# Another order for the output projection's last eight groups, with half of one tile's copies on VectorE

**Profiler page.** How to read it: one execution, slowest core, us unless ns; L and a number is a source line. 1 busy time by engine, 2 the same in 40 slices (tenths; PEclk the granted TensorE clock), 3 DMA queues, 4 the chain that set the end, 5 groups by cost and what they waited for, 6 DMA issues and landing times.

```text
span 1886.7 us, 24395 instructions
## 1 busy us (share of the span) xinstructions
PE 1801.9 (96%) x10038; PEld 1088.6 (58%) x10038; DVE 1011.6 (54%) x1654; ACT 634.5 (34%) x1052; POOL 383.7 (20%) x302
## 2 busy tenths in 40 slices
PE   6999999999999999999899999899999999999997
PEld 4778888888888888888533333333333333333332
DVE  7456655665553555434645545454454545454457
ACT  6323332333243655112232332323233232323234
POOL 0335333433333334543100000000000000000001
PEclk9999999999999999999899999999999999999998
DMA  8222222322232214627799999999999999999998
GB/s 280 77 68 68 68 68 68 84 53 67 68 98 68 67 52 164 200 97 268 280 393 428 426 426 427 426 427 427 426 427 426 427 426 426 427 426 426 426 426 336
DMA packets 147792, 503.30 MB, mean 267 GB/s; under 512 B 16696, under 2 KB 107064, under 8 KB 118880
## 3 DMA queue, kind: packets, MB, share of 16 engines
q1 hardware_dynamic: 142736, 492.67, 66.3%
q0 software_dynamic: 4944, 9.05, 1.3%
HBM read 496.84 MB, written 13.76 MB: 271 GB/s over the span
## 4 chain that ended last, share of the span: by engine, by line
PE 72%; DMA 22%; DVE 4%; ACT 1%; issue 1%; SPq 0%; POOLq 0%; POOL 0%; DVEq 0%; ACTq 0%
DMA ring<-in_w_up 21%; PE bank L2427 17%; PE bank L1993 12%; PE bank L1994 11%; PE bank L1995 11%; PE bank L2436 4%; PE bank L2400 4%; PE bank L2130 2%; PE bank L2135 1%; PE bank L2209 1%; PE bank L2456 1%; PE bank L2220 1%; PE bank L2230 1%; DVE bns L1288 1%; DVE half L1383 1%
## 5 line engine op out<-in xcount | busy, mean ns | idle before, releaser
L2427 PE MATMUL bank<-ring,xbT 128*64 128x512 f32 x2048 | 469.4, 601 | 34.7 <-DMA ring<-in_w_up 29.7
L772 POOL TENSOR_TENSOR wlo<-raw,whi 128x512 fp32r<-128x512 f32 x232 | 321.9, 1419 | 461.4 <-ACT whi L904 328.3
L1827 DVE TENSOR_TENSOR r<-r,bank 128x512 f32<-128x512 f32 x464 | 287.3, 680 | 178.4 <-PE bank L2400 178.4
L2427 PEld LDWEIGHTS bank<-ring,xbT 128*64 128x64 f32 x2048 | 145.6, 137 | 310.8 <-issue 308.9
L1993 PE MATMUL bank<-hTh,wlo 128*128 128x512 f32 x704 | 295.1, 419 | 0.5 <-DVE hTl L1313 0.4
L1994 PE MATMUL bank<-hTl,whi 128*128 128x512 f32 x704 | 276.3, 392 | 0.0
L1995 PE MATMUL bank<-hTh,whi 128*128 128x512 f32 x704 | 276.2, 392 | 0.0
L2436 PE MATMUL bank<-ring,hidT 128*64 128x512 f32 x976 | 216.3, 595 | 0.5 <-ACT hidT L1184 0.5
L820 POOL DMA_INDIRECT xb<-h_scr,idx_tok x32 | 33.8, 1056 | 837.2 <-PE bank L2412 827.6
L1832 DVE TENSOR_TENSOR yhl<-yw,yhl 64x512 fp32r<-64x512 f32 x120 | 82.7, 689 | 207.8 <-ACT yhl L1206 205.0
L1204 ACT ACTIVATE yw<-bank,wts_all 64x512 f32<-64x512 f32 x120 | 81.8, 681 | 233.4 <-PE bank L2436 231.1
(11 more groups left out here) (357 smaller groups left out, 1993.4 us busy)
## 6 DMA issues: line engine op xcount, KB each, us to landing
ring<-in_w_down SPq DMA_DIRECT2D x61, 2048.0 KB, 24.5
ring<-in_w_gate SPq DMA_DIRECT2D x59, 2048.0 KB, 25.8
ring<-in_w_up SPq DMA_DIRECT2D x59, 2048.0 KB, 21.4
raw<-in_w_in SPq DMA_DIRECT2D x44, 1024.0 KB, 5.6
raw<-in_w_o SPq DMA_DIRECT2D x16, 1024.0 KB, 5.1
ring<-in_w_gate SPq DMA_DIRECT2D x10, 1024.0 KB, 11.6
ring<-in_w_up SPq DMA_DIRECT2D x10, 1024.0 KB, 9.8
xt<-in_x SPq DMA_DIRECT2D x4, 1024.0 KB, 8.9
```

Source lines behind the costliest of these rows:

```text
L772: i = pool.tensor_tensor(wlo[sl][:, part, :], raw[sl][:, :].rearrange("p (k n) -> p k n", k=KD)[:, part, :], whi[sl][:, part, :].bitcast(F ...
L1827: dve.tensor_tensor(v, v, comb_bank(q, tt)[:, :], ALU.add).then_inc(comb_done, 1)
L2427: i = mm(GU[SLOTS * h:SLOTS * (h + 1), :], xT_[:, k, :], w[:, at_ * F:(at_ + 1) * F], start=k == 0, stop=k == KD - 1)
```

**Starting point.**

| What | Value |
|---|---|
| measured time, median of 3 | 1887.29 us |
| the profiled execution: time, span | 1888.29 us, 1886.7 us |
| TensorE busy | 1801.9 us (96%) |
| VectorE busy | 1011.6 us (54%) |
| share of the chain that ended last: TensorE, DMA, VectorE | 72%, 22%, 4% |
| VectorE, one operation that reads a 128x512 bank (L1827, mean) | 680 ns |
| DMA share of 16 engines, 885 to 890, 910 to 915, 915 to 920 us | 1.01, 1.00, 0.23 |
| granted TensorE clock, 915 to 920, 920 to 930, 935 to 940 us | 0.71, 0.50, 1.00 |
| four row stores (L682): issued, time to landing min, median, max | 900.4 to 909.3 us; 3.2, 10.2, 11.7 us |

**Computes.**

```python
mix = concat([o_a, o_b]) @ w_o                    # output projection, 512x2048 by 2048x2048
h = layer_norm(ALPHA * h + mix, ln1_g, ln1_b)     # over each token's 2048 values
glog = h @ w_route_group                          # 4 group logits
elog = h @ w_route_expert                         # 32 expert logits, the chosen group's 8 are kept
# top-2 experts of each token; each expert's tokens go through
# silu(x @ w_gate[e]) * (x @ w_up[e]) @ w_down[e], weighted and summed
h = layer_norm(ALPHA * h + ffn, ln2_g, ln2_b)
```

**Modification.** The last eight groups (strip 3, `kg_` 2 and 3) were done as tiles 0 to 3 of group 2, then tiles 0 to 3 of group 3. Now it is tiles 0, 1, 2 of group 2, tiles 0, 1 of group 3, tile 3 of group 2, and tiles 2, 3 of group 3. The copies of the fourth tile's third and fourth turned bank go from ScalarE to VectorE, with a semaphore of their own. VectorE's copies stand behind the copy of `bw` and ahead of the scaling of tiles 1 and 2.

```diff
@@ ScalarE
-            h1T_out(3, range(4))
+            h1T_out(3, range(2))
@@ VectorE
             dve.tensor_copy(bw[:, 1, :], B1[:, 0:GROUPS + E]).then_inc(bw_step, 1)
+            for b in (2, 3):
+                dve.wait_ge(h1T_ps, 4 * 3 + b + 1)
+                dve.tensor_copy(h1T[:, 4 * b:4 * b + 4, 3 * P:4 * P],
+                                [BS, BO][b - 2][:, :].rearrange("p (k n) -> p k n", k=4)).then_inc(h1T_last, 1)
             for t in (1, 2):
                 dve.wait_ge(l1_inv, t + 1)
                 dve.wait_ge(h1T_ps, 4 * t + 4)
@@ TensorE
             for nt in range(1, 4):
-                for kg_ in range(4):
+                for kg_ in range(4 if nt < 3 else 2):
                     o_tiles(nt, kg_, range(TT))
+            o_tiles(3, 2, (0, 1, 2))
+            o_tiles(3, 3, (0, 1))
+            o_tiles(3, 2, (3,))
+            o_tiles(3, 3, (2, 3))
@@ TensorE, router(t)
                 for k in range(KD):
-                    if k % 4 == 0:
+                    if k % 4 == 0 and t == 3 and k >= 8:
+                        pe.wait_ge(h1T_last, k // 4 - 1)
+                    elif k % 4 == 0:
                         pe.wait_ge(h1T_done, 4 * t + k // 4 + 1)
```

More of the change, by code:

```diff
@@ L406, in build @@
         bw_step = sem("bw_step")
-        h1T_ps = sem("h1T_ps"); h1T_done = sem("h1T_done"); logits = sem("logits")
+        h1T_ps = sem("h1T_ps"); h1T_done = sem("h1T_done"); h1T_last = sem("h1T_last"); logits = sem("logits")
         lgT_done = sem("lgT_done")
```

**Forecast.** The end of the output projection and the routing behind it were taken to bound the kernel, any lengthening going through to the end. 1887.3 us plus 2.1 us for the copies gave 1889.4 us (+0.11%), range 1887.2 to 1891.3.

**Effect.** The kernel needs nearly the same time, 0.25% more.

The kernel after takes 1891.84 us (median of 12 runs, 1890.92 to 1894.82), the kernel before 1887.34 us (median of 12, 1886.14 to 1889.07). The ratio is 1.0025, with a 95% interval of 1.0017 to 1.0032: 4.5 us slower. The profiled execution after took 1891.51 us, with a span of 1889.9 us.

What follows compares the result with a forecast made beforehand.

Steps and rivals of the forecast that it cites:

- The row stores land near 915.9 us before the change and by 921 us after it, hidden behind a gather at 922.2 us: Row stores queued behind the ring loads: landing moves from near 915.9 to by 921 us and should just stay hidden.
- Four ring loads start 5.4 us later: Side effect at the projection's end: 4 MB of ring loads start 5.4 us later, with the row stores behind them.
- The new order removes no wait of TensorE: From the projection's end TensorE runs without a gap; the new order frees VectorE about 2.8 us sooner after tile 3.
- The last weight remainder: Side effect in the projection's end: ready at 878.99 us, now wanted at about 879.8, so it should just stay hidden.
- ScalarE gains nothing from two copies fewer: ScalarE still waits for tile 2's router at about 907.1 us, so its 2 us scaling of tile 3 stays put.
- The two copies make the routing's second half 2.1 us late: VectorE's copies, 0.68 us each, delay the scaling to 908.3 us; the routing's second half starts about 2.1 us late.
- The sum: Whole kernel: 1887.3 us plus the copies' 2.1 us gives 1889.4 us, +0.11%; nothing added for the stores.
- late stores together with a longer half clock: Strongest way to over 0.2% slower: both together cost 2 us more, 1891.5 us; chance of slower 0.12.
- The stores' part: In the way to a slower kernel: the delayed ring loads push the row stores past 922 us.
- The clock's part: In the way to a slower kernel: the longer pause keeps TensorE at the half clock (0.50 at 920 to 930) longer.

**Why the prediction was wrong.**

The main cause of the 4.5 us is that the normed rows reach memory late. The new order finishes the fourth tile's third group two groups later; that group releases four ring loads of 1 MB; the DMA engines idle for 6 us (share 0.02 from 882 to 888 us) and push the four row stores behind them back. The last store landed 29.9 us after TensorE began to turn the tiles instead of 25.7, and the first gather, which reads those rows, went from 26.6 to 30.8. With the new order alone, all copies back on ScalarE, the kernel was still 3.75 us slower (ratio 1.0021, 1.0012 to 1.0031). With the whole change but two of the ring loads behind the stores, it was only 1.98 us slower, and without the copies as well 0.25 us (1.0003, 0.9994 to 1.0012). Moving those two loads was worth 3.50 us where the copies were back on ScalarE.

Step by step:

- **The row stores land near 915.9 us before the change and by 921 us after it, hidden behind a gather at 922.2 us. This step failed, and it decided the time.** 915.9 us is where the DMA share fell from 0.99, not where the last store landed. Behind it lies a tail of share 0.10, and the store issued at 909.3 with 9.9 us to landing was there at 919.2. The gather starts 0.92 or 0.93 us behind the last landing wherever the stores are the later condition, and at 920.12 it did so before the change already. So the stores had nothing to spare, where the prediction took 4.2 us (920.12 - 915.9); every microsecond that they came later was lost. Two readings ahead of the prediction pointed away from this. The profile named VectorE's `tok_all` operation as the releaser of the gather, which waits for the stores and for `idx_tok`, the operation that writes its indices, and not for `tok_all`. And the 3.2, 10.2 and 11.7 us given ahead of the prediction as the stores' time to landing mix in four gathers that read the same memory; the four stores alone took 9.9 to 11.7 us, median 10.6. The Trainium skill, "DMA: Bandwidth & Descriptors", in "Why a DMA increments its semaphore by 16 and not by 1", says that the engines of one transfer finish independently and that only the full count means that all data has landed. The trace agrees: for the 3.3 us ahead of the last landing the mean share is 0.10, and the gather still waits.
- **Four ring loads start 5.4 us later.** Right: against the start of turning they moved by 5.45 us (from 10.70 ahead of it to 5.25). The stores moved by 4.2 us.
- **The new order removes no wait of TensorE.** Right. The fourth tile was turned 9.4 us after the first began, before and after. With the order alone VectorE came to the scaling of tiles 1 and 2 only 1.1 us earlier, not 2.8, and then idled 2.10 us for the logits instead of 0.95. The last weight remainder came in time too: TensorE has no idle time in the projection's end.
- **ScalarE gains nothing from two copies fewer.** Right: it scaled the fourth tile 13.81 us after the start of turning in both kernels (907.29 - 893.48 and 906.29 - 892.48).
- **The two copies make the routing's second half 2.1 us late.** The mechanism was right and the size too small: 2.64 us. The first half began 2.70 us late where 3.0 had been forecast. But that half grew by 0.93 us, because one small operation, the scaling of the group mask, took 1.14 us instead of 0.20. This operation now fell under GpSimd's clearing of the gather buffer. With the copies alone the kernel was 2.26 us slower (ratio 1.0015, 1.0006 to 1.0024).
- **The sum.** It took the copies' 2.1 us as the whole loss, 1889.4 us, and put the stores at nothing. Where two conditions release one step, the later one counts: the gather came 4.2 us late for the stores, and the indices alone would have made it 2.4 us late (an estimate: 28.07 + 0.96 us after the start of turning, against 26.64). The prediction had named late stores together with a longer half clock as its way to a slower kernel, at 1891.5 us; 1891.84 us was measured, outside the range up to 1891.3. The stores' part was the true one. The clock's part cost nothing that shows: from the gather's start to the end the kernel took 966.6 us before and after. That 1891.5 lies so near is luck in part, as it adds 2 us to the copies' 2.1, where the stores alone made up the 4.2.

**What to carry to other kernels.**

Before a computation is reordered, look up which counts of its finished parts release transfers, and what stands behind those transfers on the queue: a pause on a saturated queue is paid by whatever comes last on it, here the stores that the next stage reads. Take the slack of a transfer from its own issue and landing, and from the start of what waits for it, not from the DMA share, which here fell 3.3 us before the last landing. Where a step waits for several things, look up in the kernel what they are before you take the profile's releaser for the cause: here two ended within 0.3 us of each other, and the one named was a third. And work placed on an in-order engine ahead of other work brings its own wait along: 1.29 us of copies cost 2.64 us, since the engine first stood idle for their data (3.58 us, and 2.44 us in the old order of the groups).

**What the runs showed of the hardware.**

One VectorE operation of one input was stretched while a GpSimd memset ran. In the three kernels whose copies stand on VectorE, the mask scaling (L1731) began while GpSimd cleared the gather buffer, and took 1.14 or 1.15 us; in the kernel before and in the two with all copies on ScalarE it ran ahead of the memset and took 0.19 or 0.20 us. After the change it runs from 908.61 to 909.75 and the memset from 907.89 to 909.69, so it ends with the memset; the operations with two inputs just ahead of it, 0.17 and 0.23 us, are not stretched, nor is a reduction of one input (0.16 us). The Trainium skill, "SBUF — State Buffer", "Who interferes with whom", says that such single-source operations can take both port pairs, one of which GpSimd shares under an exclusive lock, and that an operation with two inputs contends only with a GpSimd instruction that reads. The rows agree with both; no run moved the memset alone.

TensorE's clock fell sooner in the kernels in which it idled longer. After the change it idled 2.76 us for the first half of the routing, and the granted clock stood at 0.52 (its lower level, 1.2 GHz) from 913 to 914 us; before, with less idle time ahead of it, it was still 1.00 (2.4 GHz) there, and 0.53 only from 917. The filler of four matmuls between the halves took 3.54 us instead of 1.94. In the whole change the clock was back at 1.00 from 917 to 919 us, and the indices came 2.64 us late, no more than the second half's start. With the copies alone it stayed at 0.50 until 918 us, and the indices came 3.06 us late, 0.4 us more than the second half's start. What the slower filler and what the slower matmuls behind it took of these 0.4 us was not separated.
